# Inverse and chunk loop of a gated delta mixer in one block each, its output norm by one column per token, and modulation products spread anew

### What does this kernel compute?

```python
def unit_lower_inverse(l_strict):
    neg = -l_strict
    inv = eye + neg
    power, p = neg, 2
    while p < n:                      # n = 64: five rounds
        power = power @ power
        inv = inv @ (eye + power)
        p *= 2
    return inv

t_inv = unit_lower_inverse(l_strict)
u = t_inv @ (v * beta[..., None])
w = t_inv @ (k_beta * jnp.exp(g)[..., None])

def step(state, inp):                 # four chunks of 64 tokens
    v_new = uc - wc @ state
    out = qd @ state + qkc @ v_new
    state = state * jnp.exp(gl) + kd.T @ v_new
    return state, out
...
o_a = rmsnorm(o_a, o_norm) * jax.nn.silu(z_a)
o_b = moba_attention(q_b, k_b, v_b)   # 256 tokens: causal softmax attention
mod = cond @ mod_w[layer] + mod_b[layer]   # the modulation
```

### What does the change do?

The five rounds of the inverse become one block: the eight matrices are worked in two halves of four, with semaphores of their own, and a round carries one group of aside products (four behind the squares, four behind the products with the inverse) where it carried two. The four chunks become one block with two buffers for the state; the update of the state is issued ahead of the output's products, and four aside products stand between the first product and the wait for the new values, four at the end. The last chunk no longer updates the state. The block of scaled keys and values carries 16 aside products, where it had 12. The output norm no longer computes its root on a 128x1024 array: it calls the second block's `head_norms`, which sums each token's squares into a column, takes reciprocal and root of eight columns, and spreads them again with diagonal matrices. The attention carries 16 aside products; what is left, 16, runs in the block that ends the aside, just ahead of the output projection.

```diff
+    def keep_row(self, act, j):
+        name, g, c0, n_c = self.jobs[j]
+        act.wait_ge(self.unit_used.sem, self.aside_unit + 4 * (j + 1))
+        if self.stored0 + j:
+            act.wait_ge(self.row_stored.sem, self.stored0 + 16 * n_c * j)
+        self.nc.scalar.activation(self.row, self.ps[:, self.aside_banks[j % len(self.aside_banks)], :], ACT.Copy
+                                  ).then_inc(self.row_moved.sem, 1)
+    def store_row(self, sp, j):
+        name, g, c0, n_c = self.jobs[j]
+        sp.wait_ge(self.row_moved.sem, self.moved0 + j + 1)
+        for c in range(n_c):
+            sp.dma_start(self.dram[f"rows_{name}"][g // 4, :, c, g % 4 * 4:g % 4 * 4 + 4, :].rearrange("q m p -> q (m p)"),
+                         self.row[c:P:32, :]).then_inc(self.row_stored.sem, 16)
+    def fetch_group(self, sp, j):
+        for u in range(self.aside_unit + 4 * j, self.aside_unit + 4 * (j + 1)):
+            self.fetch(sp, u + RING)
+    def groups_hosted(self, first, n):
+        kept = [j for j in range(first, first + n - 1)]
+        self.row_moved.up(n - 1), self.row_stored.up(sum(16 * self.jobs[j][3] for j in kept))
+        self.n_used += 4 * n
+        self.products_at += 8 * n
+        self.to_keep = [first + n - 1]
...
+                    if hosted and 1 <= h <= heads:
+                        self.aside_products(pe, hosted0 + (h - 1) * hosted // heads, hosted0 + h * hosted // heads)
...
+            if hosted:
+                self.aside_counted(block, hosted0, hosted0 + hosted)
+                self.keep_rows(block)
...
-        span = 2
-        while span < CHUNK:
-            with self.block() as block:
-                @block.tensor
-                def _(pe):
-                    times(pwT, pw, 0)
-                    times(pw, pwT, 2)
-            with self.block() as block:
-                @block.vector
-                def _(dve):
-                    v.tensor_copy(pw, two(0))
-
-                @block.scalar
-                def _(act):
-                    s.activation(pwT, two(2), ACT.Copy)
-                self.aside(block, 8)
-            with self.block() as block:
-                @block.tensor
-                def _(pe):
-                    times(pw, invT, 4)
-            with self.block() as block:
-                @block.vector
-                def _(dve):
-                    v.tensor_tensor(invT, invT, two(4), ALU.add)
-                self.aside(block, 8)
-            span *= 2
+        rounds = CHUNK.bit_length() - 2
+        half = PR // 2
+        part = lambda x, i: x[:, i * half:(i + 1) * half, :]
+        bank = lambda b: ps[:, b, :].rearrange("p (c m) -> p c m", m=P)
+        made, kept, turned, terms, added = (self.powers_made, self.powers_kept, self.turned_kept, self.inverse_made,
+                                            self.inverse_added)
+        group0 = self.products_at // 8
+        assert self.products_at % 8 == 0
+        def half_times(lhsT, rhs, b, i):
+            for p in range(i * half, (i + 1) * half):
+                ins = nc.tensor.matmul(ps[:, b, p % half * P:(p % half + 1) * P], lhsT[:, p, :], rhs[:, p, :],
+                                       start=True, stop=True)
+            return ins
+        with self.block() as block:
+            @block.tensor
+            def _(pe):
+                for n in range(rounds):
+                    for i in range(2):
+                        if n:
+                            pe.wait_ge(turned.sem, turned.n + 2 * (n - 1) + i + 1)
+                        half_times(pwT, pw, i, i)
+                        half_times(pw, pwT, 2 + i, i).then_inc(made.sem, 1)
+                    self.aside_products(pe, 8 * (group0 + n), 8 * (group0 + n) + 4)
+                    for i in range(2):
+                        pe.wait_ge(kept.sem, kept.n + 2 * n + i + 1)
+                        if n:
+                            pe.wait_ge(added.sem, added.n + 2 * (n - 1) + i + 1)
+                        half_times(pw, invT, 4 + i, i).then_inc(terms.sem, 1)
+                    self.aside_products(pe, 8 * (group0 + n) + 4, 8 * (group0 + n) + 8)
+            @block.vector
+            def _(dve):
+                for n in range(rounds):
+                    for i in range(2):
+                        dve.wait_ge(made.sem, made.n + 2 * n + i + 1)
+                        v.tensor_copy(part(pw, i), bank(i)).then_inc(kept.sem, 1)
+                    for i in range(2):
+                        dve.wait_ge(terms.sem, terms.n + 2 * n + i + 1)
+                        v.tensor_tensor(part(invT, i), part(invT, i), bank(4 + i), ALU.add).then_inc(added.sem, 1)
+            @block.scalar
+            def _(act):
+                for n in range(rounds):
+                    for i in range(2):
+                        act.wait_ge(made.sem, made.n + 2 * n + i + 1)
+                        s.activation(part(pwT, i), bank(2 + i), ACT.Copy).then_inc(turned.sem, 1)
+                    if n:
+                        self.keep_row(act, group0 + n - 1)
+            @block.sync
+            def _(sp):
+                for n in range(rounds):
+                    self.fetch_group(sp, group0 + n)
+                    if n:
+                        self.store_row(sp, group0 + n - 1)
+        for x in (made, kept, turned, terms, added):
+            x.up(2 * rounds)
+        self.groups_hosted(group0, rounds)
...
-            self.aside(block, 12)
+            self.aside(block, 16)
...
-        state = A.take(HEADS, P)
+        states = [A.take(HEADS, P) for _ in range(2)]
         vnew = vbeta
         hv = lambda x: x.rearrange("p (h t) c -> p h t c", t=TT)
         oview = two(4)
-        for n in range(T // CHUNK):
-            t, r = n // nch, slice(n % nch * CHUNK, (n % nch + 1) * CHUNK)
-            if n:
-                with self.block() as block:
-                    @block.tensor
-                    def _(pe):
+        chunks = T // CHUNK
+        place = lambda n: (n // nch, slice(n % nch * CHUNK, (n % nch + 1) * CHUNK))
+        carried, valued, updated, stated = self.carried, self.values_made, self.updates_made, self.states_made
+        group0 = self.products_at // 8
+        assert self.products_at % 8 == 0
+        with self.block() as block:
+            @block.tensor
+            def _(pe):
+                for n in range(chunks):
+                    t, r = place(n)
+                    old = states[n % 2]
+                    if n:
+                        pe.wait_ge(stated.sem, stated.n + n)
                         for h in range(HEADS):
-                            nc.tensor.matmul(ps[:, 0, h * P:(h + 1) * P], wT[:, h * TT + t, :], state[:, h, :],
-                                             start=True, stop=True)
-                with self.block() as block:
-                    @block.vector
-                    def _(dve):
-                        v.tensor_tensor(hv(vnew)[r, :, t, :], hv(u)[r, :, t, :],
-                                        ps[r, 0, :].rearrange("p (h c) -> p h c", h=HEADS), ALU.subtract)
-            else:
-                with self.block() as block:
-                    @block.vector
-                    def _(dve):
-                        v.tensor_copy(hv(vnew)[r, :, t, :], hv(u)[r, :, t, :])
-            with self.block() as block:
-                @block.tensor
-                def _(pe):
+                            ins = nc.tensor.matmul(ps[:, 0, h * P:(h + 1) * P], wT[:, h * TT + t, :], old[:, h, :],
+                                                   start=True, stop=True)
+                        ins.then_inc(carried.sem, 1)
+                    self.aside_products(pe, 8 * (group0 + n), 8 * (group0 + n) + 4)
+                    pe.wait_ge(valued.sem, valued.n + n + 1)
+                    if n < chunks - 1:
+                        for h in range(HEADS):
+                            p = h * TT + t
+                            ins = nc.tensor.matmul(ps[:, 2, h * P:(h + 1) * P], kdec[r, p, :], vnew[r, p, :],
+                                                   start=True, stop=True)
+                        ins.then_inc(updated.sem, 1)
                     for h in range(HEADS):
                         p = h * TT + t
                         if n:
-                            nc.tensor.matmul(oview[:, p, r], state[:, h, :], qT[:, p, r], start=True, stop=False)
+                            nc.tensor.matmul(oview[:, p, r], old[:, h, :], qT[:, p, r], start=True, stop=False)
                         nc.tensor.matmul(oview[:, p, r], vnew[r, p, :], qk[r, p, r], start=(n == 0), stop=True)
-                    for h in range(HEADS):
-                        p = h * TT + t
-                        nc.tensor.matmul(ps[:, 2, h * P:(h + 1) * P], kdec[r, p, :], vnew[r, p, :],
-                                         start=True, stop=True)
-            with self.block() as block:
-                @block.vector
-                def _(dve):
-                    for h in range(HEADS):
```

(87 more changed lines are left out.)

### Where does the old version spend its time?

One profiled execution on the slowest core, in us unless ns is written; L12 is line 12 of the kernel. 1 busy time (PEld: TensorE's weight loads), 2 busy tenths in 40 slices (PEclk: granted clock), 3 DMA queues, 4 the chain that ended last, 5 costly groups with the idle time before them and its releaser, 6 DMA issues. The chain is left out here.

```text
span 3815.9 us, 54799 instructions
## 1 busy us (share of the span) xinstructions
PE 3382.4 (89%) x20488; PEld 2890.5 (76%) x20488; DVE 2146.6 (56%) x4063; ACT 1445.7 (38%) x2229; POOL 41.6 (1%) x66
## 2 busy tenths in 40 slices
PE   5976999999999778999999999799876999976897
PEld 4843899998888566999997887577545787754797
DVE  3512379875888612599776887434754433233453
ACT  3311344444555322444444554332323332232343
POOL 0000000000000000000000000000110000000000
PEclk8996999999999887999999999899987999978898
DMA  5474466656888542566657887223551333220353
GB/s 164 145 270 145 131 204 196 179 176 185 242 242 242 167 133 61 175 212 182 178 177 225 242 242 218 79 72 117 206 167 51 88 93 93 84 66 6 106 168 123
DMA packets 225069, 596.63 MB, mean 156 GB/s; under 512 B 27425, under 2 KB 97441, under 8 KB 224577
## 3 DMA queue, kind: packets, MB, share of 16 engines
q1 hardware_dynamic: 219504, 588.03, 50.4%
q10 hardware_dynamic: 5328, 5.43, 0.4%
HBM read 558.16 MB, written 35.19 MB: 155 GB/s over the span
## 5 line engine op out<-in xcount | busy, mean ns | idle before, releaser
L2024 PE MATMUL ps<-h_split,split_layer 128*128 128x256 f32 x6144 | 775.1, 286 | 10.2 <-DVE split_layer L1813 10.2
L2024 PEld LDWEIGHTS ps<-h_split,split_layer 128*128 128x128 f32 x6144 | 748.9, 192 | 13.1 <-DVE split_layer L1813 13.1
L2170 PE MATMUL ps<-split_layer,h_split 128*128 128x512 f32 x3072 | 701.2, 391 | 13.8 <-DVE h_split L2154 13.8
L2170 PEld LDWEIGHTS ps<-split_layer,h_split 128*128 128x128 f32 x3072 | 579.7, 189 | 134.9 <-DVE split_layer L2137 14.1
L587 PE MATMUL ps<-h_parts_ffn,split_ffn 128*128 128x512 f32 (+1 forms) x2112 | 382.4, 342 | 14.9 <-DVE split_ffn L555 8.6
L587 PEld LDWEIGHTS ps<-h_parts_ffn,split_ffn 128*128 128x128 f32 x2112 | 331.5, 193 | 66.3 <-issue 17.0
L1813 DVE TENSOR_TENSOR split_layer<-ring,split_layer 128x1024 fp32r<-128x1024 f32 x256 | 312.4, 1222 | 80.5 <-ACT split_layer L1952 78.9
L2137 DVE TENSOR_TENSOR split_layer<-ring,split_layer 128x1024 fp32r<-128x1024 f32 x256 | 313.7, 1225 | 0.1
L555 DVE TENSOR_TENSOR split_ffn<-ring,split_ffn 128x1024 fp32r<-128x1024 f32 x132 | 160.4, 1225 | 255.1 <-ACT split_ffn L541 247.2
L1960 ACT ACTIVATE kept_layer<-ps 128x256 f32<-128x256 f32 x256 | 98.6, 385 | 459.6 <-PE ps L2024 459.6
L2119 ACT ACTIVATE split_layer<-ring 128x1024 fp32r<-128x1024 f32 x256 | 267.9, 1046 | 4.6 <-PEq L312 4.6
(11 more groups left out here) (556 smaller groups left out, 3889.9 us busy)
## 6 DMA issues: line engine op xcount, KB each, us to landing
ring<-in_experts SPq DMA_DIRECT2D x512, 512.0 KB, 3.9
ring<-in_mod SPq DMA_DIRECT2D x96, 512.0 KB, 4.9
ring<-in_ada SPq DMA_DIRECT2D x96, 512.0 KB, 4.5
ring<-in_ffn_in SPq DMA_DIRECT2D x88, 512.0 KB, 3.6
hidden_layer<-kept_layer SPq DMA_DIRECT2D x256, 128.0 KB, 2.0
x_sb<-hidden_layer SPq DMA_DIRECT2D x256, 128.0 KB, 3.9
ring<-in_ffn_out SPq DMA_DIRECT2D x44, 512.0 KB, 3.7
ring<-in_peer_q SPq DMA_DIRECT2D x32, 512.0 KB, 3.6
```

Source lines behind the costliest of these rows:

```text
L2024: ins = nc.tensor.matmul(ps[:, 4 + j % 2, 0:T], w[:, part, c], self.hsplit[:, moving, k, :], start=(k == 0 and n == 0), stop=(k == KT - 1 ...
L2170: ins = nc.tensor.matmul(ps[:, 2 * t + h, :], wsplit(j, a)[:, t * P:(t + 1) * P], w[:, b, h * 512:(h + 1) * 512], start=(j == 0 and n == 0 ...
```

### How fast was the old version?

| what | value |
| --- | --- |
| median of three runs | 3819.09 us (3815.25 to 3819.92) |
| the profiled execution, its own time | 3817.63 us |
| its span, from first to last instruction in the trace | 3815.9 us |
| mean granted TensorE clock over the span | 0.932 |
| busy share: TensorE, VectorE, ScalarE | 89%, 56%, 38% |
| us 206 to 258 (rounds of the inverse): clock, DMA | 1.00, 286 GB/s |
| us 258 to 279 (into the keys and values): clock, DMA | 0.84, 212 GB/s |
| us 279 to 330 (chunk loop, its first part): clock, DMA | 0.56, 165 GB/s |
| us 330 to 345: clock, DMA | 0.61, 204 GB/s |
| us 345 to 395 (norm, rotation, attention): clock, DMA | 0.74, 88 GB/s |

### What did the forecast say?

The order of blocks, with neither TensorE nor DMA full, was taken to bound the mixer; -34 (inverse) - 17 (loop) - 5 (norm) + 1.5 + 3 + 10 (moved products) = -41.5 us, so 3777 us, range 3760 to 3794.

### What happened to the run time?

The kernel needs nearly the same time, 0.40% less.

| | before | after |
| --- | --- | --- |
| median of six runs each, us | 3819.51 (3815.25 to 3826.10) | 3805.33 (3799.98 to 3810.23) |
| ratio, 95% interval | | 0.9960 (0.9948 to 0.9973) |
| span of the profiled execution, us | 3815.9 | 3803.9 |
| output projection of the first mixer begins at, us | 391.7 | 372.1 |

The account below looks back on a forecast made before the run.

Parts of the forecast that it names:

- 40 displaced modulation products: Aside products removed from the merged blocks, 20 units, to go elsewhere: 1.5, 3 and 10 us more, four nearly free.
- The chain's gain: First mixer's inverse and chunk loop as single blocks without block edges: about 34 and 17 us given back.
- A round: Inverse: copies and adds hide behind the other half and the aside; 8.3 us a round, five give back about 34.
- The loop: Four chunks without block edges: 11 us a chunk, less if the clock rises; about 17 us given back.
- Four more products beside the scaled keys: Moved aside products in the block of scaled keys and values: about 1.5 us more.
- Sixteen in the attention: Moved aside products in the first mixer's attention: about 3 us more.
- The last sixteen: Exposed aside products: four units in the ring, four still to come, last row stored; about 10 us more.
- the four behind the rotation: Moved aside products placed behind the rotation: nearly free.
- The norm's 5 us: Output norm: two reciprocals of 3.35 us shrink to one of eight columns, against more hand-overs; about 5 us less.
- The rival I named: Unlanded units hold up in-order TensorE; rounds and chunks keep pace, norm gains nothing: 3834 us; slower by over 0.2%: 0.03.

### Why was the prediction wrong?

The prediction said 3777 us (3760 to 3794): 56 us off by the new forms of inverse, loop and norm, 14.5 us back for 40 displaced modulation products. Measured were 3805.33 us against 3819.51 before: faster, as forecast, but by 14.2 us, a third of the 41.5. Of the 27.3 us that are missing, the moved products account for 22.1 and the norm for 6.0; inverse and loop gave 5.1 more than forecast, and the rest lies outside these stages.

**The chain's gain was right for the inverse and the loop.** A round was to be TensorE's own work, 7.8 us, with some waits 8.3. It took 7.74, without a gap, and the five rounds gave 34.5 us for 34 forecast. The loop was to give 17 us and gave 21.6. Part of it ran at full clock: its granted clock was 0.80, up from 0.56, and one product took 1.16 us in two chunks and 2.08 in the third. With two buffers for the row and its store on a queue of its own, the loop's granted clock was 0.66 and it took 41.1 us, a gain of 17.2. So what the loop gave above its forecast goes with the clock, and was luck.

**The steps that failed are the prices of what was moved.** Four more products beside the scaled keys were put at 1.5 us and the stage grew by 7.2. Sixteen in the attention were put at 3 us and cost 10.1. The last sixteen, ahead of the output projection, were put at about 10 us and cost 19.3. Together 36.6 us, where 14.5 were forecast; only the four behind the rotation were as cheap as expected (12.6 us against 12.7). With the last 32 products left out the kernel took 3773.8 us, and those two stages went back from 27.3 and 21.3 us to 17.2 and 1.6. This tail is the main cause of the small gain: it costs 29.8 of the 56.1 us won in inverse (34.5) and loop (21.6), where 13 were forecast.

**Of the overrun, 9.9 us are the row's.** I had priced products, loads and the store of the very last row. Each group of eight also leaves a row, copied by ScalarE and stored by a DMA, with one buffer. Before, a store was asked for at the head of a block, ahead of that block's own loads. After, inside the long blocks SyncE asks for it behind the loads of its group, and the two groups of the attention, and those of the last block, are copied one behind the other. Ten copies then waited for a store, 56.7 us in all, where one had waited 4.1, and at a block's edge every engine waited with them. With two buffers for the row, nothing else changed, the kernel took 3790.3 us and the projection began 15.2 us earlier; 12 us of that lie outside the chunk loop, whose clock differed. In the three stages of the moved products two buffers took off 9.9 us: their excess over the kernel before fell from 36.6 to 26.8 us. Another 2.2 us came off the stage of u and w between them.

**The other 12 us of the overrun are told by the traces alone.** With two buffers attention and the last block still took 23.8 and 18.8 us. Of the last block, 12.8 us passed from its first aside product to its last copy (339.2 to 352.0) and 4.3 us more until the projection began, the last store's landing among them. The forecast had 10 us for all of it. TensorE alone spent 8.9 us on these products in the changed kernel, and 5.1 us on the sixteen in the attention, which were to cost 3. Part of that is the low clock: the granted clock was 0.65 in the scaled keys and 0.66 in the last block, where sixteen matmuls took 3.29 and 3.52 us and not the 1.92 of full clock. How much of the 12 us the clock is, no run separates.

**The norm's 5 us was wrong in sign.** Its reciprocal did shrink from 3.35 us, twice, to 0.20. Yet the stretch around it grew by 1.0 us, and with the old norm put back into the changed kernel it took 18.0 us in place of 22.6. (The stretch of before, 21.6 us, held the one copy that waited 4.1 us for a store, so 4.6 us is the fairer measure.) The norm's own chain is the shorter one, 10.3 us against 11.5 and a multiplication, as forecast in sign. But its aside products come at the end of the block, which ends 2.9 us behind the chain, and the row's store lands 4.8 us after its request, with fresh loads ahead of it, and not 1.7; the load of the stored rows waits for it. I had read the norm's chain alone.

**The rival I named was not what happened.** I had TensorE, working in order, held up by units that had not landed, so that rounds and chunks kept their pace. No product of the rounds waited for one. Such waits did come further on: 2.4 us in the scaled keys, 2.8 in the first chunk, 3.2 ahead of the rotation and 2.4 at the tail, 10.8 us in all, where there had been 8.4 before.

**What stays open.** The projection began 19.6 us earlier, and the whole kernel is 14 us faster by its medians, 12 in the profiled executions. The way from there to the end, in code that did not change, took 3424.2 us before and 3431.8 after, but from 3426.1 to 3437.9 us in the five variants, so the profile of before is the lowest of seven. Between two marks in unchanged code, ahead of a feed-forward stage, 42.6 us became 47.4, with the granted clock at 0.74 and 0.68. The ratio's interval, 10 to 20 us, holds both 14 and 19.6, and no run tells a small loss downstream from this scatter. The Trainium skill, in "TensorE: Matmul & The Clock Gate", section "What's actually happening", says that how many matmuls run at the low clock varies from run to run of the same kernel; by that rule a part of the difference can be no effect of the change, and the spread of 3424 to 3438 us over the same code agrees.

### What carries over to other kernels?

Work that fills gaps has a tail of its own: price not only its products but what each group leaves behind, a copy, a store, a buffer to come free. Merging blocks can move those hand-overs from the head of a block, where they are hidden, to its end, where every engine waits; a second buffer took 15 us off here. Before gap-filling work is taken out of one place, look where the last of it will stand: at the end there is no gap to fill, and here 32 of 160 products cost 29.8 us.

### What did the runs show of the hardware?

- What waited for a store of 8 KB went on 1.7 us after its request with no fresh loads ahead of it, and 4.8 us after it with four loads of 512 KB just ahead. With the store on ScalarE's queue and the loads on SyncE's it was 4.8 us too, at the same place.
- Where the store was asked for right behind its copy, and not behind a group's loads, copies waited for a store twice and not ten times, and the projection began 9.2 us sooner.
- The same chunk loop took 32.7 to 41.1 us in six profiles of its new form, at granted clocks of 0.93 down to 0.66, though no edit touched its matmuls. Where variants differ in TensorE's idle time, compare the stages that the clock leaves alone.
